# A decoder step's RWKV mixer: four prompt tiles in one stage, and key lengths kept in one row per head

**Profile.** The page is one execution under the profiler, slowest core; times in us unless marked ns, Lnnn a source line. Parts: engine busy times, 40 slices in busy tenths (PEclk is TensorE's granted clock), DMA queues, the critical chain, the costliest instruction groups (busy, mean ns, idle before and its releaser), DMA issues. The chain is left out here.

```text
span 5330.2 us, 99808 instructions
## 1 busy us (share of the span) xinstructions
PE 4778.4 (90%) x39364; PEld 4586.7 (86%) x39364; DVE 3141.6 (59%) x6341; ACT 1670.6 (31%) x2570; POOL 363.3 (7%) x194
## 2 busy tenths in 40 slices
PE   7768596999999999999987676969899999999998
PEld 7647496899999999999985465969899999999998
DVE  3564478875555555557735644888755555555576
ACT  2322222882222222222123222228722222222222
POOL 0200054000000000000002000540000000000000
PEclk9878798999999999999998787989999999999999
DMA  3330121664333333325323301216743333333253
GB/s 96 109 143 1 61 97 47 179 199 179 115 120 133 116 115 116 131 111 177 119 86 125 120 2 70 90 45 192 210 164 130 115 115 117 135 117 115 105 196 120
DMA packets 390832, 631.24 MB, mean 118 GB/s; under 512 B 29184, under 2 KB 327680, under 8 KB 348800
## 3 DMA queue, kind: packets, MB, share of 16 engines
q1 hardware_dynamic: 388640, 620.74, 33.1%
q10 hardware_dynamic: 2016, 8.26, 0.4%
HBM read 526.52 MB, written 152.36 MB: 127 GB/s over the span
## 5 line engine op out<-in xcount | busy, mean ns | idle before, releaser
L228 PE MATMUL ex_op<-ex_ah,ex_vl 128*128 128x288 f32 x3584 | 1066.6, 298 | 7.4 <-DVE ex_acc L2305 6.4
L230 PE MATMUL ex_op<-ex_ah,ex_vh 128*128 128x288 f32 x3584 | 1057.7, 295 | 0.0
L229 PE MATMUL ex_op<-ex_al,ex_vh 128*128 128x288 f32 x3584 | 1056.1, 295 | 0.0
L2305 DVE TENSOR_TENSOR ex_acc<-ex_acc,ex_op 128x576 f32<-128x576 f32 x896 | 672.6, 754 | 549.0 <-PE ex_op L230 535.0
L228 PE MATMUL ex_hp<-x_hi,ex_ul 128*128 128x288 f32 x3072 | 906.2, 295 | 18.4 <-PEq L122 15.8
L230 PE MATMUL ex_hp<-x_hi,ex_uh 128*128 128x288 f32 x3072 | 907.1, 295 | 0.0
L229 PE MATMUL ex_hp<-x_lo,ex_uh 128*128 128x288 f32 x3072 | 906.2, 295 | 0.0
L228 PEld LDWEIGHTS ex_op<-ex_ah,ex_vl 128*128 128x128 f32 x3584 | 674.2, 188 | 14.9 <-DVE ex_acc L2305 14.9
L230 PEld LDWEIGHTS ex_op<-ex_ah,ex_vh 128*128 128x128 f32 x3584 | 673.8, 188 | 0.0
L229 PEld LDWEIGHTS ex_op<-ex_al,ex_vh 128*128 128x128 f32 x3584 | 673.1, 188 | 0.0
L2254 ACT ACTIVATE ex_vh<-ex_v 128x2048 fp32r<-128x2048 f32 x128 | 245.6, 1918 | 1138.1 <-PE ex_op L230 858.7
(11 more groups left out here) (414 smaller groups left out, 8843.1 us busy)
## 6 DMA issues: line engine op xcount, KB each, us to landing
ex_u<-in_peer_uT SPq DMA_DIRECT2D x128, 1024.0 KB, 7.7
ex_v<-in_peer_v SPq DMA_DIRECT2D x128, 1024.0 KB, 6.8
gate_matrix<-g_stage SPq DMA_DIRECT2D x18, 4096.0 KB, 15.9
ex_g<-gate_matrix SPq DMA_DIRECT2D x128, 576.0 KB, 4.9
dec_k<-in_cache_kT SPq DMA_DIRECT2D x16, 1536.0 KB, 10.4
dec_v<-in_cache_v SPq DMA_DIRECT2D x16, 1536.0 KB, 8.0
out_s_k<-in_cache_k_kept SPq DMA_DIRECT2D x128, 190.5 KB, 6.2
out_s_v<-in_cache_v_kept SPq DMA_DIRECT2D x128, 190.5 KB, 6.2
```

Of the source, the lines that this page charges most:

```text
L228: nc.tensor.matmul(out, w_lo, x_hi, start=first, stop=False)
L229: nc.tensor.matmul(out, w_hi, x_lo, start=False, stop=False)
L230: return nc.tensor.matmul(out, w_hi, x_hi, start=False, stop=last)
L2305: nc.vector.tensor_tensor(a, a, o[:, :, 0:HALF], ALU.add).then_inc(s.added, 1)
```

**Old kernel.**

- time, median of 3 runs: 5326.66 us (5324.56 to 5328.09)
- the profiled execution: 5332.04 us, span 5330.2 us
- mean granted TensorE clock: 0.943
- busy: TensorE, VectorE, ScalarE: 4778.4 us (90%), 3141.6 us (59%), 1670.6 us (31%)
- preparation, layer 0: 331 to 391 us of the span
- four prompt tiles, layer 0: 391 to about 513 us

**Task.**

```python
ps = pf + (p_prev - pf) * mu                       # shift and mix
r, k, v, wd, ad, gd = split(ps)
decay = exp(-exp(-softplus(-(w0 + tanh(wd) @ w_up)) - 0.5))
a = sigmoid(a0 + ad @ a_up)
g = sigmoid(gd) @ g_up
kk = hd(k * k_k)                                   # 6 heads of 64
kk = kk / maximum(sqrt(sum(kk * kk, axis=-1)), 1e-12)
k = k * (1 + (a - 1) * k_a)
def step(S, (r_t, w_t, k_t, v_t, kk_t, a_t)):
    sa = S @ (-kk_t)
    S = S * w_t + outer(sa, kk_t * a_t) + outer(v_t, k_t)
    return S, S @ r_t
o = (groupnorm(o) * ln_w + ln_b + sum(r * k * r_k) * v) * g
```

**Modification.** The loop over prompt tiles becomes one stage for all four: the semaphore counts run on from tile to tile, the staged operands have two buffers (those of keys and receptances lie in the space of `proj_rw`, which is not needed any more), and VectorE makes one of the five parts of the next tile's operands after each of the five levels at which the inverse is folded. In the preparation, the squares and the scaled keys are made on ScalarE; a product with `heads` sums the squares into one row per head, with the tokens cut into quarters that lie on different partitions; square root, maximum and reciprocal work on 128 x 144 elements; a product with `head_back` spreads the result back over the features, and VectorE multiplies it with the keys out of PSUM. The factor of the decay moves into the scale of the exponentials. The mixer's small weights are loaded at the end of the attention stage ahead. `head_back` is built once at the start of the program, by a memset and twelve small loads.

```diff
-                   "turned_in", "valued", "scaled", "back", "back_in", "zeroed", "dve_step") as (block, s):
+                   "turned_in", "valued", "scaled", "back", "back_in", "zeroed", "mixer_in", "dve_step") as (block, s):
+                rw = m.rw
+                mixer_loads = ((rw.shift, m.dram.state_shift), (rw.mu, m.dram.rwkv_mu), (rw.vec, m.dram.rwkv_vec),
+                               (rw.wa, m.dram.rwkv_wa), (rw.g, m.dram.rwkv_g))
...
+                for dst, src in mixer_loads:
+                    sp.dma_start(dst[:], src[m.l]).then_inc(s.mixer_in, 16)
+                sp.wait_ge(s.mixer_in, 16 * len(mixer_loads))
...
+    COLS, QUARTER = 32, T // 4
+    quarters = [(slice(q * COLS, (q + 1) * COLS), slice(q * QUARTER, (q + 1) * QUARTER)) for q in range(4)]
...
-        shift = ctx.enter_context(sbuf(nc, "rw_shift", [P, NB_RW, REQ], F32))
+        heads = ctx.enter_context(sbuf(nc, "rw_heads", [P, PAIRS, COLS], F32))
+        length = ctx.enter_context(sbuf(nc, "rw_length", [P, QUARTER], F32))
         last_p = ctx.enter_context(sbuf(nc, "rw_last_p", [P, NB_RW, 1], F32))
         last_s = ctx.enter_context(sbuf(nc, "rw_last_s", [P, NB_RW, REQ], F32))
-        mu = ctx.enter_context(sbuf(nc, "rw_mu", [P, NB_RW], F32))
-        vec = r.vec
-        wa_up = ctx.enter_context(sbuf(nc, "rw_wa", [P, PAIRS * P], F32))
-        g_up = ctx.enter_context(sbuf(nc, "rw_g", [P, PAIRS * P], F32))
-        ps = ctx.enter_context(psum(nc, "rw_ps", [P, 6, 512], F32))
...
+        heads = ctx.enter_context(sbuf(nc, "rw_heads", [P, PAIRS, COLS], F32))
+        length = ctx.enter_context(sbuf(nc, "rw_length", [P, QUARTER], F32))
...
+        shift, mu, vec, wa_up, g_up = m.rw.shift, m.rw.mu, r.vec, m.rw.wa, m.rw.g
+        ps = ctx.enter_context(psum(nc, "rw_ps", [P, 8, 512], F32))
+
+        def of_quarter(q):
+
+            return ps[:, q, 0:PAIRS * QUARTER].rearrange("p (c t) -> p c t", c=PAIRS)
...
-                for dst, src in ((shift[:], m.dram.state_shift[m.l]), (mu[:], m.dram.rwkv_mu[m.l]), (vec[:], m.dram.rwkv_vec[m.l]),
-                                 (wa_up[:], m.dram.rwkv_wa[m.l]), (g_up[:], m.dram.rwkv_g[m.l])):
-                    sp.dma_start(dst, src).then_inc(s.loaded, 16)
...
+                pe.wait_ge(s.heads_made, 1)
+                pe.wait_ge(s.squared, PAIRS)
+                for rows, t in quarters:
+                    for c in range(PAIRS):
+                        ins = nc.tensor.matmul(ps[rows, 6, 0:QUARTER], heads[:, c, :], sq[:, c, t],
+                                               start=c == 0, stop=c == PAIRS - 1)
+                ins.then_inc(s.summed, 1)
...
-                pe.wait_ge(s.squared, 1)
-                for n, (c, half, t) in enumerate(halves):
-                    ins = nc.tensor.matmul(ps[:, n, 0:HALF], m.pair_ones[:], sq[:, c, t], start=True, stop=True)
-                ins.then_inc(s.summed, 1)
-                pe.wait_ge(s.rooted, 6)
+                pe.wait_ge(s.inverted, 1)
+                for q, (rows, t) in enumerate(quarters):
+                    for c in range(PAIRS):
+                        ins = nc.tensor.matmul(of_quarter(q)[:, c], m.head_back[rows, c, :], length[rows, :],
+                                               start=True, stop=True)
+                ins.then_inc(s.spread, 1)
+                pe.wait_ge(s.unit, 1)
...
+                act.wait_ge(s.k_mixed, 1)
+                for c in range(PAIRS):
+                    nc.scalar.activation(sq[:, c, :], diff[:, 3 + c, :], ACT.Square,
+                                         scale=vec[:, KK, c:c + 1]).then_inc(s.squared, 1)
+                    nc.scalar.activation(r.kk[:, c, :], diff[:, 3 + c, :], ACT.Copy,
+                                         scale=vec[:, KK, c:c + 1]).then_inc(s.scaled, 1)
...
+                act.wait_ge(s.summed, 1)
+                nc.scalar.activation(length[:], ps[:, 6, 0:QUARTER], ACT.Sqrt).then_inc(s.rooted, 1)
...
-                act.wait_ge(s.summed, 1)
-                for n, (c, half, t) in enumerate(halves):
-                    nc.scalar.activation(sq[:, c, t], ps[:, n, 0:HALF], ACT.Sqrt).then_inc(s.rooted, 1)
...
-                nc.scalar.activation(r.inv[:], r.cum[:], ACT.Exp, scale=-1.0).then_inc(s.decays, 1)
-                nc.scalar.activation(r.end[:], r.end[:], ACT.Exp).then_inc(s.decays, 1)
-                nc.scalar.activation(r.prev[:], r.prev[:], ACT.Exp).then_inc(s.decays, 1)
+                nc.scalar.activation(r.inv[:], r.cum[:], ACT.Exp, scale=DECAY).then_inc(s.decays, 1)
+                nc.scalar.activation(r.end[:], r.end[:], ACT.Exp, scale=-DECAY).then_inc(s.decays, 1)
+                nc.scalar.activation(r.prev[:], r.prev[:], ACT.Exp, scale=-DECAY).then_inc(s.decays, 1)
...
+                nc.scalar.activation(r.cum[:], r.cum[:], ACT.Exp, scale=-DECAY).then_inc(s.decays, 1)
...
+                st = Steps(pool, s.pool_step)
+                st.link(nc.gpsimd.memset(heads[:], 0.0))
+                for c in range(PAIRS):
+                    ins = nc.gpsimd.tensor_copy(heads[:, c, 2 * c:2 * c + 2], m.pair_ones[:, 0:P:HD])
+                ins.then_inc(s.heads_made, 1)
                 nc.gpsimd.memset(r.state[:], 0.0)
-                for c in range(PAIRS):
-                    pool.wait_ge(s.lengths, c + 1)
-                    nc.gpsimd.tensor_tensor(r.kk[:, c, :], r.kk[:, c, :], sq[:, c, :], ALU.mult).then_inc(s.unit, 1)
...
-                dve.wait_ge(s.loaded, 80)
...
-                st.link(shift_mix(3, 6, lambda n: diff[:, n, :]))
+                shift_mix(3, 6, lambda n: diff[:, n, :]).then_inc(s.k_mixed, 1)
                 k_ = diff[:, 3:6, :]
-                for c in range(PAIRS):
-                    ins = nc.vector.tensor_scalar(r.kk[:, c, :], k_[:, c, :], vec[:, KK, c:c + 1], None, ALU.mult)
-                st.link(ins)
-                nc.vector.tensor_tensor(sq[:], r.kk[:], r.kk[:], ALU.mult).then_inc(s.squared, 1)
...
-                st.link(nc.vector.tensor_scalar(r.ld[:], r.ld[:], -DECAY, None, ALU.mult))
...
+                dve.wait_ge(s.rooted, 1)
+                st.link(nc.vector.tensor_scalar(length[:], length[:], 1e-12, None, ALU.max))
+                nc.vector.reciprocal(length[:], length[:]).then_inc(s.inverted, 1)
...
-                dve.wait_ge(s.rooted, 6)
-                st.link(nc.vector.tensor_scalar(sq[:], sq[:], 1e-12, None, ALU.max))
-                for c in range(PAIRS):
-                    nc.vector.reciprocal(sq[:, c, :], sq[:, c, :]).then_inc(s.lengths, 1)
-                for c in range(PAIRS):
-                    dve.wait_ge(s.unit, c + 1)
-                    nc.vector.tensor_tensor(r.b[:, c, :], r.b[:, c, :], r.kk[:, c, :], ALU.mult)
+                dve.wait_ge(s.spread, 1)
+                dve.wait_ge(s.scaled, PAIRS)
+                for q, (rows, t) in enumerate(quarters):
+                    ins = nc.vector.tensor_tensor(r.kk[:, :, t], r.kk[:, :, t], of_quarter(q), ALU.mult)
+                ins.then_inc(s.unit, 1)
+                dve.wait_ge(s.unit, 1)
+                nc.vector.tensor_tensor(r.b[:], r.b[:], r.kk[:], ALU.mult)
...
-def rwkv_prompt_tile(nc, m, r, tile):
+def rwkv_prompt(nc, m, r):
...
-        kr = sb("rp_kr", [P, PAIRS, 2, P])
-        ki, bi = sb("rp_ki", [P, PAIRS, P]), sb("rp_bi", [P, PAIRS, P])
-        ke, be, vs = sb("rp_ke", [P, PAIRS, P]), sb("rp_be", [P, PAIRS, P]), sb("rp_vs", [P, PAIRS, P])
-        dc = sb("rp_dc", [P, PAIRS, NC])
+        kr2 = m.proj_rw[:].rearrange("p n t -> p (n t)")[:, 0:4 * PAIRS * P].rearrange(
+            "p (x c b w) -> p x c b w", x=2, c=PAIRS, b=2)
+        ki2, bi2, ke2, be2, vs2 = (sb("rp_" + n, [P, 2, PAIRS, P]) for n in ("ki", "bi", "ke", "be", "vs"))
+        dc2 = sb("rp_dc", [P, 2, PAIRS, NC])
...
+                def stage_part(i, part):
+
+                    t, x = slice(i * P, (i + 1) * P), i % 2
+                    kr = kr2[:, x]
+                    if part == 0:
+                        if i >= 2:
+                            dve.wait_ge(s.o_made, (i - 1) * NC)
+                        nc.vector.tensor_tensor(kr[:, :, 0, :], r.kk[:, :, t], r.prev[:, :, t], ALU.mult)
+                    elif part == 1:
+                        nc.vector.tensor_tensor(kr[:, :, 1, :], r.r[:, :, t], r.cum[:, :, t], ALU.mult)
+                    elif part == 2:
+                        nc.vector.tensor_tensor(bi2[:, x], r.b[:, :, t], r.inv[:, :, t], ALU.mult).then_inc(s.staged, 1)
+                    elif part == 3:
+                        nc.vector.tensor_tensor(ki2[:, x], r.k[:, :, t], r.inv[:, :, t], ALU.mult).then_inc(s.staged, 1)
+                    elif part == 4:
+                        nc.vector.tensor_tensor(ke2[:, x], r.k[:, :, t], r.end[:, :, t], ALU.mult)
+                        nc.vector.scalar_tensor_tensor(out=be2[:, x], in0=r.b[:, :, t], scalar=-1.0, in1=r.end[:, :, t],
+                                                       op0=ALU.mult, op1=ALU.mult).then_inc(s.staged, 1)
+
```

(237 more changed lines are left out.)

163 lines of the change are left out of this document (80 added, 83 removed).

**Forecast.** Prompt tiles were taken as bound by TensorE except at the seams, the preparation's end as set by VectorE. The sum: 5326.7 - 33 (seams) - 17 (preparations) + 2 (start) = 5279 us, range 5262 to 5298.

**After the run.** Run time went down by 1.3%.

The changed kernel takes 5259.3 us (median of 4 runs, 5256.5 to 5263.66) against 5327.38 us (4 runs, 5324.56 to 5331.76) before: a ratio of 0.987, 95% interval 0.9854 to 0.9885. That is 68 us less, where the prediction said 48, and just under its range.

What follows compares the result with a forecast made beforehand.

Steps and rivals of the forecast that it cites:

- the seams: Between prompt tiles: making the next tile's operands in VectorE's idle time saves 5.5 us at each of three per layer, 33 us.
- the preparations: Stage ahead of the prompt tiles, once per layer: 8.4 us less each with the loads, 17 us for two layers.
- The part for the clock: At each seam: about 1.2 us more gained, because the first products after a gap ran at the lower clock.
- The 0.3 us charged for a delayed copy: At each seam: a cost of about 0.3 us where the staging delays a copy.
- The loads: In the preparation: VectorE's wait of 4.35 us for them goes.
- The preparation's chain: VectorE loses about 14 us; TensorE and ScalarE become the chain, with waits of 2.7, 4 and 3 us; 4 us kept.
- The start: At the program's start: twelve small loads cost perhaps 2 us, once.
- The strongest way to no gain: Four unrolled tiles make engines wait for instructions, TensorE's chain eats the preparation's gain: near 5335 us; slower given 0.02.

**Why the prediction was wrong in size, and right in direction.**

The prediction said 5279 us, 48 us less; measured were 5259.3 us, 68 us less. It named the two places that gain and the mechanism in each. Both were priced too low, one of them by almost half: of the 20 us missed, 8 lie in the seams (41 us instead of 33) and 12 in the preparations (29 instead of 17).

**The main cause of the outcome.** About 41 us come from the six seams between prompt tiles and about 29 us from the two preparations; 1.8 us go back at the start. In layer 0 the tiles went from 122.1 to 101.7 us and the preparation from 60.1 to 45.4 us; layer 1 is alike. With the tiles' part alone the kernel took 5287.4 us against 5324.6 us of the kernel before in the same session; with the preparation's part alone it took 5289.9 us. In the kernel with one part alone, that part's stretch had about the length that it has with the full change (tiles 101.2 and 100.9 us against 101.1 and 101.2, from their first operand to that of the sample tile; preparation 45.1 and 44.1 us against 45.4 and 45.8).

**The seams: right mechanism, 5.5 us said, 6.8 us found.** TensorE's idle time of 4.6 us at each seam went entirely, as said. The part for the clock was too small. Before, the tile's first products ran behind the gap at the lower level, 1.2 GHz; from the first product of a tile to its squares took 5.7 us (423.18 to 428.85 us of the span), and 4.0 us (400.55 to 404.52 us) after. That is 1.7 us where 1.2 us was said, and the next tile's start also overlaps the old one's end by some 0.3 us. That the 1.7 us is the clock and not the operands being ready shows in the kernel with one stage but each tile's operands made late: at a granted clock of 1.00 the same distance was 3.8 us there too. The 0.3 us charged for a delayed copy did not show: 4.6 + 1.7 + 0.3 is 6.6 of the 6.8 us. Most of it is the end of the stage with the turn of the loop: with the operands made late in one stage, a seam cost only 1.4 us more on average than in the full change. It was 0.7 us at two seams of three, with a gap of 0.65 us; at the third the gap was 1.02 us, the clock fell to 0.50 and the seam cost 2.5 us.

**The loads: right.** VectorE's wait of 4.35 us for them is gone, and the attention stage in which they now come got no longer by it that could be seen: from VectorE's first work in it, 75.0 and 75.2 us in the two layers before, 71.8 and 75.4 us after.

**The preparation's chain: the step that failed.** The prediction said that VectorE loses 14 us of work per layer, but that TensorE and ScalarE become the chain and give most of it back. VectorE's work fell by 14.5 us (52.98 to 38.49 us busy). The prediction then gave back 9.7 us of it to new waits of 2.7, 4 and 3 us, for the square roots, the spread and the bonus products; they were 0, 1.13 and 3.37 us, 4.5 in all. So the preparation gained 14.7 and 14.3 us and not 8.4. The reason given was that each new set of twelve products of 144 columns (the sums of the squares over a head, and the spread of the inverse lengths back over the features) would take 6 us, reckoned from six products of 288 columns (6.13 us) at the lower clock. They took 3.08 us (the sums) and 3.74 us (the spread) at that same clock. The number of columns was the wrong measure: each quarter of the tokens has its own 32 output partitions or its own 32 rows of weights, and such products ran side by side. With the sums forced into one group of output partitions they took 5.90 us in layer 1, most of it at the same clock. Forced over all 128 rows, the spread took 3.21 us; with only the sums forced into one group it took 2.06 us, both at a granted clock of 1.00. The Trainium skill says this under TensorEngine Tiling (Array Packing), Key Properties: different tiles can load weights and multiply in parallel. The traces agree here, with a factor of 1.9 for the sums and 1.6 for the spread.

**But the packing isn't why the preparation was short.** With the sums all in one group and the spread over all rows, so that neither set overlaps, the preparation took 46.6 us, 1.2 us of which came from the padding that this needed, and VectorE's three waits were again 4.5 us in all. By the prediction's pricing it would have taken 51.7 us. The six products behind the sums (the a products, with `rw_wa`) then ran at a granted clock of 1.00 and took 3.17 us instead of 6.13. What the sums cost more (5.35 us instead of 3.08), the clock gave back. The second thing wrong in the step was thus to hold the clock at its lower level for a TensorE that was being given more work. The products behind the sums ran at 1.00 in all four layers traced with the longer sums, and in one of eight with the short ones: 6.13 us in both layers of the changed kernel, and with the preparation's part alone 6.12 us in one layer and 3.17 us in the other. The gap just ahead of them doesn't explain it: the kernel before idled 2.55 us there, but neither the short nor the long sums left any gap. Part of the sums' cost was also never on the chain: in the changed kernel they run while ScalarE reads the products ahead of them (2.43 us). The a products start 4.15 us after those products end, where they started 2.55 us after them before, so 3.08 us of sums delay them by 1.6 us.

**The start: right.** 2 us said, 1.8 us found.

**The strongest way to no gain** that the prediction named was that four tiles of unrolled code stall the fetch of instructions. No such stall shows: the second tile takes 23.7 us with TensorE busy for 21.8 us of it.

**What stays open.** The kernel with the preparation's part alone was 7 us faster than its stretches account for, at the edge of its interval. What raises the clock behind the sums, and why it rose behind the short ones in one layer and not in the other, is not settled, nor how much of a seam was the end of the stage and how much the turn of the loop. The two kernels with the spread over all rows were timed once each, so what is said of them rests on their traces.

**What to carry to other kernels.**

- Where a loop's body is one stage, price the seam as the idle time of the bounding engine plus the slower start behind it: here 4.6 + 1.7 us, and only 1.4 us of it on average needed work made ahead; the rest went with the stage's end and the turn of the loop.
- Before pricing small products by their columns, look at which partitions they read and write: sets that use different groups of 32 took half to two thirds of the time here. And before giving a gain back to TensorE at its lower clock, ask whether the added products bring it to the higher one: here the set behind the longer sums did so in four layers of four.
- A gain of one engine in a chain over three is worth what remains after the new waits; here 10 of 14.5 us.

**What the runs showed of the hardware.**

- Twelve float32 products of 144 columns with 128 rows and 32 output partitions each took 3.08 us over four groups at a granted clock of 0.50, and 5.90 us in one group, the clock at 0.50 for nearly all of it.
- Twelve float32 products of 144 columns with 128 output partitions took 2.06 us when each used 32 rows, over four groups, and 3.21 us when each used all 128 rows, both at a granted clock of 1.00.
- Six products of 288 columns took 6.13 us at 1.2 GHz and 3.17 us at 2.4 GHz. The same set changed level between two layers of one execution.
- GpSimd's four copies of 32 x 384 elements slowed VectorE while they ran; its memset of 128 x 1536 elements ahead of them did not (two operations of VectorE took 1.55 us beside it, as without it). The timelines of the changed kernel and of the one with the spread over all rows, for the same VectorE operation:

```profile
331.44 1.75 DVE L944 TENSOR_TENSOR rw_diff<-proj_rw 128x1533 f32<-128x1533 f32 x1
```

```profile
335.77 3.66 POOL L934 COPY rwkv_o<-head_back 32x384 f32<-32x384 f32 x4
335.82 2.05 DVE L949 TENSOR_TENSOR rw_diff<-proj_rw 128x1533 f32<-128x1533 f32 x1
```

The Trainium skill says in Advanced Engine Details and Errata, GPSIMD Details, that the Pool engine (GpSimd's) shares a read and a write interface with VectorE and conflicts with VectorE instructions that have two inputs in SBUF. This operation takes both its inputs from SBUF, so by that rule some slowing is expected; the trace shows 0.3 us on an operation of 1.75 us.
